# Unread TensorE products in the pauses of the router and of the second layer's norm

**Profile.** How to read it: one execution, slowest core, us unless ns; L and a number is a source line. 1 busy time by engine, 2 the same in 40 slices (tenths; PEclk the granted TensorE clock), 3 DMA queues, 4 the chain that set the end, 5 groups by cost and what they waited for, 6 DMA issues and landing times.

```text
span 1111.8 us, 14676 instructions
## 1 busy us (share of the span) xinstructions
PE 1017.9 (92%) x5952; PEld 691.1 (62%) x5952; DVE 497.8 (45%) x1139; ACT 302.4 (27%) x565; POOL 18.4 (2%) x14
## 2 busy tenths in 40 slices
PE   5999999999997999969979999999999979976766
PEld 3755658888786555535557556788888755532334
DVE  2134488686653333324331445865375244322224
ACT  3232222251403332312232221333331133221212
POOL 0000110000000000000000002000000000000000
PEclk9999999999998999999989999999999989988898
DMA  9972535495986879999995324655269569999993
GB/s 372 387 322 88 202 136 207 200 367 198 410 353 261 356 317 429 427 428 427 430 426 192 121 106 151 236 218 227 93 287 413 224 264 428 427 428 429 426 427 126
DMA packets 24251, 332.62 MB, mean 299 GB/s; under 512 B 2816, under 2 KB 3072, under 8 KB 4224
## 3 DMA queue, kind: packets, MB, share of 16 engines
q1 hardware_dynamic: 24192, 331.76, 72.6%
HBM read 330.70 MB, written 1.05 MB: 298 GB/s over the span
## 4 chain that ended last, share of the span: by engine, by line
PE 75%; DMA 19%; DVE 2%; ACT 2%; SPq 2%; issue 1%; another core or an unknown queue 0%; DVEq 0%
PE pair L581 16%; PE pair L637 13%; DMA extra<-in_w_down 11%; PE pair L729 8%; PE pair L899 7%; PE pair L866 4%; DMA extra<-in_w_gu 4%; PE pair L927 4%; PE pair L917 4%; PE pair L603 3%; DMA ring<-in_w_in 3%; PE pair L806 2%; PE pair L839 2%; PE pair L646 2%; SPq L481 2%; PE pair L760 1%
## 5 line engine op out<-in xcount | busy, mean ns | idle before, releaser
L581 PE MATMUL pair<-hT,ring 128*128 128x256 f32 x832 | 182.0, 380 | 0.0
L581 PEld LDWEIGHTS pair<-hT,ring 128*128 128x128 f32 x832 | 157.6, 190 | 23.5 <-issue 2.4
L637 PE MATMUL pair<-ring,hT 128*128 128x512 f32 (+1 forms) x384 | 150.9, 549 | 0.0
L637 PEld LDWEIGHTS pair<-ring,hT 128*128 128x128 f32 x384 | 70.4, 190 | 70.2 <-issue 69.8
L899 PE MATMUL pair<-ring,qT 128*32 128x512 f32 x704 | 82.2, 604 | 14.5 <-DMA ring<-in_w_gu 14.5
L866 PEld LDWEIGHTS pair<-gate,hT 128*128 128x128 f32 x640 | 80.3, 204 | 19.2 <-issue 19.2
L866 PE MATMUL pair<-gate,hT 128*128 128x128 f32 x640 | 85.6, 291 | 1.8 <-DVE gate L1510 1.8
L1205 DVE SCALAR_TENSOR_TENSOR extra<-ring,cond,extra 128x512 f32<-128x512 f32 x112 | 84.2, 752 | 4.0
L899 PE MATMUL pair<-extra,qT 128*32 128x512 f32 x448 | 61.0, 677 | 21.6 <-DMA extra<-in_w_gu 21.6
L1581 DVE SCALAR_TENSOR_TENSOR xT<-pair,mod,xT 128x256 f32<-128x256 f32 x144 | 59.7, 477 | 24.0 <-PE pair L927 22.8
L927 PEld LDWEIGHTS pair<-gate,bT 128*128 128x128 f32 x288 | 54.0, 193 | 22.4 <-issue 15.6
(11 more groups left out here) (287 smaller groups left out, 1231.2 us busy)
## 6 DMA issues: line engine op xcount, KB each, us to landing
ring<-in_w_gu SPq DMA_DIRECT2D x38, 2048.0 KB, 23.9
extra<-in_w_gu SPq DMA_DIRECT2D x26, 2048.0 KB, 28.2
ring<-in_w_ada SPq DMA_DIRECT2D x24, 2048.0 KB, 11.9
ring<-in_w_down SPq DMA_DIRECT2D x21, 2048.0 KB, 30.8
ring<-in_w_in SPq DMA_DIRECT2D x14, 2048.0 KB, 35.3
ring<-in_w_gates SPq DMA_DIRECT2D x12, 2048.0 KB, 7.5
extra<-in_w_down SPq DMA_DIRECT2D x11, 2048.0 KB, 20.2
ring<-in_w_branch SPq DMA_DIRECT2D x6, 2048.0 KB, 7.5
```

The source lines that it names most:

```text
L581: m = mm(dst[:, j * S:(j + 1) * S], w[:, k, j * P:(j + 1) * P], rhs[:, k, :], start=k == 0, stop=k == KD - 1)
L637: m = mm(dst[:, 512 * t:512 * t + n], hT[:, k, t * P:t * P + P], w[:, k, :], start=k == 0, stop=k == KD - 1)
```

**Starting point.**

- measured, median of 3: 1111.99 us (1111.83 to 1112.08)
- the profiled execution: 1113.65 us, span 1111.8 us
- granted TensorE clock, mean: 0.969
- TensorE matmuls, busy: 1017.9 us, 92% of the span
- VectorE, ScalarE busy: 497.8 us, 302.4 us
- weights and the rest from HBM: 330.70 MB, 298 GB/s over the span
- TensorE's pause ahead of `colC`, layer 0: 2.1 us
- its pause ahead of the places, layer 0: 2.5 us
- its pause ahead of the gather, layer 0: 0.9 us
- its pause ahead of `in0`, layer 1: 3.9 us
- granted clock, 349 to 352, 352 to 354, 354 to 356 us: 1.00, 0.90, 0.50
- granted clock, 889 to 892, 892 to 895, 895 to 898 us: 1.00, 0.65, 0.50
- DMA share, 356 to 358 and 358 to 360 us: 0.04, 0.00

**Task.**

```python
for l in range(DEPTH):
    mod = cond @ w_ada[l] + b_ada[l]
    shift1, scale1, gate1, shift2, scale2, gate2 = jnp.split(mod[:, None, :], 6, axis=-1)
    h = rms_norm(x, norm_attn_g[l]) * (1.0 + scale1) + shift1
    x = x + gate1 * mixer_block(h, ...)
    h = rms_norm(x, norm_ffn_g[l]) * (1.0 + scale2) + shift2
    x = x + gate2 * moe_ffn(h, router_w, router_b, ...)
return rms_norm(x, final_norm_g)

# moe_ffn: the router
affinity = jax.nn.sigmoid((t @ router_w).astype(F32))
biased = (affinity + router_b.astype(F32)).reshape(-1, N_GROUPS, EXPERTS_PER_GROUP)
group_score = jnp.sum(lax.top_k(biased, GROUP_SCORE_TOPK)[0], -1)
best_group = jnp.argmax(group_score, -1)
in_group = jnp.take_along_axis(biased, best_group[:, None, None], axis=1)[:, 0]
_, local = lax.top_k(in_group, TOP_K)
...
for e in range(N_EXPERTS):
    he = jax.nn.silu(t @ w_gate[e]) * (t @ w_up[e])
    y = y + combine[:, e:e + 1] * (he @ w_down[e])
```

**Modification.** A helper issues products of the matrix of ones with 256 columns of constants. Nobody reads their results, and no semaphore is raised by them. Seven stand in the second layer behind the sum of squares. In the router of both layers, four stand behind the sums of the adaLN rows, five behind `colC` and one behind the places. They write parts of PSUM that hold nothing any more.

```diff
+            def keep_clock(dst, n):
+
+                for _ in range(n):
+                    mm(dst, ones[:], consts[:, 0:256], start=True, stop=True)
+
...
                 m.then_inc(full_of(l, "norm1"), 1)
                 if l:
+                    keep_clock(psum[1][:, 0:256], 7)
                     pe.wait_ge(ev("scatter_added"), last * 2 + 1)
...
                 batch = BATCHES[l, "adaC"]
                 pe.wait_ge(*ada_read(batch[1]))
                 add_partitions(bank(l, "adaC"), 0, late_sums, True).then_inc(full_of(l, "adaC"), 1)
+                idle = psum[2][:, 512:768]
+                keep_clock(idle, 4)
                 ada_columns(l, "colC", "adaC", 2, 64)
+                keep_clock(idle, 5)
                 dst = claim(l, "places")
                 pe.wait_ge(ev("experts_chosen"), l + 1)
                 mm(dst[:, 0:2 * NE], upper, words(chosen, TT * NE), start=True, stop=True, skip_group_check=True)
...
                     m.then_inc(ev("first_gathered" if v is None else f"gathered{half}"), 1)
 
+                keep_clock(idle, 1)
                 for t in range(TT):
                     taken(pe, l, f"xt{t}")
                 pe.wait_ge(ev("first_slots"), l + 1)
```

**Outcome.** The kernel now needs 0.65% less time.

The changed kernel took 1104.61 us, the median of four executions (1103.75 to 1107.67), and the kernel before 1111.91 us beside it. The ratio is 0.9935 with a 95% interval of 0.9917 to 0.9953, so the change is worth 7.3 us, and between 5.2 and 9.2 us. The profiled execution was the slowest of the four, 1107.67 us with a span of 1105.9 us and a mean granted clock of 0.981, against 0.969 before.

A forecast was written before the change was run, and what follows sets the result against it. TensorE's waits on short VectorE and ScalarE chains, and the half clock behind them, were taken as the bound, not throughput. Router and norm gains summed to about 8.1 us; the forecast was 1104.2 us, range 1101.5 to 1108.

The forecast's parts named there:

- The mechanism: Router stretches and layer 1's norm: TensorE pauses drop the clock to 0.50 or 0.51; unread products fill them, removing no work.
- the sum: Gather, seats and norm gains of both layers added together: about 8.1 us less, if the clock stays up.
- The products are free if they fit the pause: Router and norm pauses: batches of 1.7, 2.2, 0.4 and 3.0 us are each shorter than their pause, so off the chain.
- The routers: Both layers' routers: first gather 1.8 us less in layer 0, 2.5 in layer 1, plus 0.5 each from the seats.
- The gather: First 32 matmuls of each router: from 5.54 us in layer 0 and 6.31 in layer 1 to 1.98+1.79 us.
- the six small products of the seats: Router of each layer: 1.48 us at half clock, estimated to take 0.5 us less in each.
- The norm: Second layer, first 64 matmuls behind the norm: 16.85 to 13.81 us, 3.0 less, perhaps 0.2 given back through ScalarE's piecewise hT.
- It reaches the end: Mixer and experts: mixer is TensorE-bound, and weight transfers restart when TensorE releases a buffer, so the gain carries through.
- The stalls met at another phase: Experts' stretches: stalls there meet the clock at another phase, which may give or take about 2 us.

**Why the prediction was right, and where its terms were off.**

The forecast was 1104.2 us, 7.8 us less than before, and the measured time 1104.61 us, 7.3 us less, inside the range of 1101.5 to 1108. A second set of executions gave the change 5.2 us (3.3 to 7.0) by its ratio and 6.7 by its medians, so the size is less settled than the first comparison looks. The mechanism held in the traces; that the time came within 0.4 us is in part luck, as eight executions of the changed kernel lay between 1103.75 and 1107.67 us, and its first profile holds 4.0 us lost in the opening, for which the sum had no term.

**The main cause: TensorE's clock.** The kernel is faster because the unread products keep the granted clock at 1.00 (2.4 GHz) through pauses in or behind which it fell to 0.50 (1.2 GHz), so that the real matmuls behind them run at full speed. With the very same products made 2 columns wide instead of 256 the clock fell to 0.50 again, the first gather took 6.15 us instead of 3.81, and the kernel took 1112.52 us against 1112.55 for the kernel before. That kernel differs from the changed one in the width alone. Over the executions for which it is known, the mean granted clock was 0.970 in the kernel before (30 executions), 0.971 with the 2-column products (10) and 0.982 in the changed kernel (8). By the Trainium skill, page "TensorE: Matmul & The Clock Gate", section "What's actually happening", a clock gate gives TensorE these two states, set by how busy it has been of late. The traces agree: every drop and rise read here fits two levels, and stretches with a value in between, such as 0.70 over 352 to 355 us with the 2-column products, lie around a change.

**The products are free if they fit the pause.** It was forecast that 1.7, 2.2, 0.4 and 3.0 us of products fit pauses of 2.1, 2.5, 0.9 and 3.9 us and stay off the chain of waits. That was right: 0.2 to 0.4 us of wait is left ahead of each step of the router, and 0.9 us behind the norm.

**The routers.** Forecast were 2.3 us less in layer 0 and 3.0 in layer 1. The profiles of the kernel before and of the changed one show 17.75 to 15.55 us, 2.2 less, and 18.53 to 15.41 us, 3.1 less. The gather gave what was said (5.54 and 6.31 to 3.81 us), and the six small products of the seats gave 0.64 us each layer where 0.5 was estimated.

**The norm: a term sized from one trace.** Forecast was 2.8 us less in the first matmuls of `in0`. The two profiles give 2.7. But two other traces, one without the norm's products and one with them 2 columns wide, have 15.80 us in that place, not 16.86, so that the products save 1.6 us against them. The matmuls of `in0` stood at the low clock from their start at 573.2 us until nearly 579 us in the kernel before, and for little over 3 us in each of those two. So how long the clock stays low is not fixed, and where it falls later or rises earlier, there is less to win. It isn't a property of the program either: the router of layer 0 took 17.75 us in the kernel before and 18.30 us in the kernel with the norm's products alone, and the two programs are the same up to there. In layer 1's router it was 17.70 us in one trace without products, and 18.5 in two, of which one had 2-column products. Over the traces the three places are worth 2.2 to 2.8, 1.6 to 2.7 and 2.3 to 3.1 us, 6.1 to 8.6 in sum; the 8.1 of the forecast's sum lies near the upper end.

**It reaches the end.** It was forecast that the mixer passes the gain on and that the experts' weight transfers, which stand still during the gather, restart earlier with it. Both hold in the traces: the mixer of layer 1 took 295.83 to 295.85 us in all seven. In layer 0 the last expert weights landed 194.55 us after the first visit began, in the kernel before and in the changed one alike (194.3 to 194.6 us in all seven), so the transfers moved forward with the router. The last stretch from the first visit of layer 1 to the end took 206.5 to 207.9 us, with and without the gain ahead of it.

**The stalls met at another phase.** About 2 us were allowed for that in either direction. It came to 1.6 us in favour between the two profiles: before, the clock was at 0.77 in the mean of 560 to 564 us, behind the wait for the last expert weights of layer 0, and at 1.00 there after. The traces don't support calling it the change's merit: with the routers' products alone the stretch was slow (210.40 us) though its program is that of the changed kernel up to there (209.01 us), and with the norm's products alone it was fast (208.82 us) though its program is that of the kernel before up to there (210.64 us).

**What the forecast had not seen: the opening.** The profiled execution of the changed kernel reached the first router 4.0 us late, in code that the change does not touch. 0.7 us were a later landing of weights and 3.35 us a clock of 0.50 at 40 to 46 us, after a pause of 3.0 us; the same kernel run again had the same pause and kept 1.00. The Trainium skill says on the page "TensorE: Matmul & The Clock Gate", section "What's actually happening", that the monitoring behind the clock runs freely and isn't reset when a kernel starts. By that, the same pause can bring a fall in one execution and none in another, and these two traces agree with it, though they don't show the cause.

**Left open.** With the products in the routers alone the profile showed the full 5.3 us of gain (2.2 and 3.1) but seven executions gave only 2.6 us by the ratio, 4.1 at most, and 3.4 by the medians. With those of the norm alone it was 2.0 and 2.5 us, and the whole change gave 5.2 and 6.7 us beside the same executions of the kernel before, somewhat more than the sum of the two. So the trace alone would have promised more than the times gave. The slower of the seven executions had lower mean clocks (0.972 to 0.975 against 0.976), so at least a part of what they lost was clock; where they lost it is not known. Four products more in the opening's pause did not narrow the scatter (4.2 us against 3.9).

**What to carry to other kernels.**

Where TensorE pauses for 2 to 4 us and the profile shows 0.50 behind the pause, price the pause by the matmuls behind it: here 14.9 us of pauses in the norm and the two routers (3.9 and twice 5.5) dragged 6 to 9 us of loss after them. In this kernel wide products that nobody reads, a little shorter than the pause and into PSUM that nobody holds, won that back, and 2-column ones did not. Size the gain from several traces, because one profile has its own accidents of the clock, here up to 3.4 us in one place.

**What the runs showed that was not expected.**

- A TensorE that the records show as busy can lose its clock. With the 2-column products it stood at 2.40 of 3 us busy from 352 to 355 us, and the granted clock was 0.70 there and 0.50 right behind.
- Program pieces repeated to 0.02 us when neither the clock nor a transfer interfered: 306.11 or 306.12 us from the landing of `in0`'s weights in layer 0 to the first router in six of seven traces, 295.83 to 295.85 us for the second mixer. The seventh trace took 3.35 us more to the first router, and its granted clock was 0.50 at 40 to 46 us.
- One kernel on one chip spread over 4.7 us in 22 executions (1110.26 to 1114.97), where the four beside the first measurement had lain within 0.3 us. Three or four executions that agree do not bound the scatter.
